# Depthwise convolution split between the matmul and the vector engine, and a bf16 hi/lo broadcast of reciprocals

## The chip, the cores and the metric

One Trainium2 chip, all 8 cores. Each core runs the same program on its own share of the tokens: a batch element has 4096 latent tokens and 256 context tokens, two cores share an element, and each owns 2048 latent tokens. The metric is the device time of the slowest core, in microseconds. PE is TensorE, DVE is VectorE, ACT is ScalarE, POOL is GpSimd.

## The reference, cut to what matters

```
def conv_module(h, w_in, dw_w, dw_b, ln_g, ln_b):          # odd layer
    a, b, g = jnp.split(h @ w_in, 3, axis=-1)
    y = a * jax.nn.sigmoid(b)
    y = conv(y, dw_w, padding 15 on both sides, one filter of 31 taps per channel) + dw_b
    y = jax.nn.silu(layer_norm(y, ln_g, ln_b))
    return y * jax.nn.silu(g)

def diff_attend(q, k, v, lam):                             # even layer, 8 heads, two maps a head
    s = jnp.einsum('mbhqd,mbhkd->mbhqk', q, k).astype(jnp.float32) * (B_QK_DIM ** -0.5)
    p = jax.nn.softmax(s, axis=-1)
    p = p[0] - lam * p[1]
    return jnp.einsum('bhqk,bhkd->bhqd', p.astype(v.dtype), v)
```

The model has two layers of width 2048. The even one runs gated mixing and differential attention, the odd one the convolution module; every layer ends in a projection and a gated residual.

## The kernel before

The program is one function, `build_program`. It records instructions in program order into one queue per engine through `P.op` and `P.dma`, with a `Buf` for each buffer. An instruction waits for the last writer of what it reads, and for the last writer and all readers since of what it writes. The engines run their queues in order. `P.barrier()` between stages makes every engine wait for all. Lines are those of the kernel and of the profile; in a call that spans lines the profile may give a line next to the call's.

**Attention** (`attn_phase`, L743 to L877). For each of 8 heads the 2176 queries of a core are taken in five blocks, four of 512 and one of 128 (`FT`), and for each block there are 34 steps `kt` over 128 keys. A step has two score matmuls of 64 rows (L794, L796) into a pair of PSUM banks, one exponential on ACT over both (L855), and four matmuls with its result: the two value products (L863, L864) and two 32-row sums of the softmax denominators (L865, L867). The scores are issued two steps ahead. After the last step of a block `epilogue` (L800) copies the two products and the denominators out on DVE (L803 to L805), takes now and then a piece of the modulation work (`lazy_step`), and leaves four pieces for steps 3, 8, 13 and 18 of the next block: `stage_0` inverts the denominators on DVE (L809), `stage_a` (L811) broadcasts the first row over 128 partitions with a one-row f32 matmul (L812) and multiplies (L814), `stage_b` does the same for the second (L818, L820), combines both (L822) and squares on ACT (L825), and `stage_c` normalizes (L829 to L838).

**Convolution stage** (L952 to L1063). The 2048 channels go in 16 chunks `cc` of 128, channels on the partitions, tokens along the free dimension. In program order a chunk has:

- on POOL the weight load of the next chunk (`w3load`, L978);
- on DVE 31 diagonal 128x128 matrices, one for each tap (L997), into one of two buffers `dg2`;
- five tiles of tokens, four of 512 and a halo tile of 128. A tile has 48 matmuls (L1012; 32 for the halo) into three of banks 0 to 5, in turn, the sigmoid on ACT (L1016), the product on DVE into the bf16 buffer `glub` (L1020), and the SiLU of the gate (L1023). The halo's product is masked into both ends of `glub` (L1027 to L1033);
- the convolution in four blocks `j4` of 512 tokens. Each is one accumulation of 31 matmuls, diagonal matrix times shifted `glub` (L1045), into bank 6 or 7 in turn. ACT copies it with the bias into `ych`, f32 (L1049), and squares it (L1052). POOL adds the block to `acc_s` (L1055) and its square to `acc_q` (L1058), which give mean and variance later;
- the store of the chunk's `ych` (L1061).

`ych` and `glub` have two buffers each, by the parity of the chunk, and one `Buf` for a whole buffer of 2048 tokens. After the stage, L1073 and on turn `acc_s` and `acc_q` into mean and rstd (first matmul at L1075), normalize, and project out (L922).

Of the kernel before, what the change touches and what calls it, by code (L numbers as in the profile page):

```python
# [7 lines left out]
F32 = mybir.dt.float32  # L8
BF16 = mybir.dt.bfloat16
AF = mybir.ActivationFunctionType  # L10
ALU = mybir.AluOpType
# [6 lines left out]
NOWN = 2048  # L18
# [174 lines left out]
def build_program(debug=False, stop_after=None):  # L193
    nc = bass.Bass("TRN2", target_bir_lowering=False)
    P = Prog(nc)
# [54 lines left out]
    AR = Arena(arena_t[:, :], ARENA_WORDS)  # L250
    pp = [nc.alloc_psum_tensor("pp%d" % i, [128, 2, 512], F32) for i in range(4)]

    def bank(k):
        return pp[k // 2][:, k % 2, :]
    pbuf = [Buf("bank%d" % k) for k in range(8)]
# [5 lines left out]
    onesb = AR.alloc([128], BF16)  # L261
    onesf = AR.alloc([128], F32)
# [17 lines left out]
    dww = AR.alloc([16, 31], F32)  # L280
# [6 lines left out]
    b_const = Buf("const")  # L287
# [12 lines left out]
    for l in range(2):  # L300
# [19 lines left out]
                                          op0=ALU.mult), reads=[b_const], writes=[b_const])  # L320
    P.op("dve", lambda e: e.tensor_tensor(out=lamrow[0:1, 0:64], in0=lamrow[0:1, 0:64], in1=lamrow[0:1, 64:128],
                                          op=ALU.mult), reads=[b_const], writes=[b_const])
    P.op("dve", lambda e: e.tensor_tensor(out=lamrow[0:1, 128:192], in0=lamrow[0:1, 128:192],
                                          in1=lamrow[0:1, 192:256], op=ALU.mult), reads=[b_const], writes=[b_const])
    P.op("dve", lambda e: e.reduce_sum(out=lamtmp[0:1, 0:1], in_=lamrow[0:1, 0:64], axis=mybir.AxisListType.X),
         reads=[b_const], writes=[b_const])
    P.op("dve", lambda e: e.reduce_sum(out=lamtmp[0:1, 1:2], in_=lamrow[0:1, 128:192], axis=mybir.AxisListType.X),
         reads=[b_const], writes=[b_const])
# [414 lines left out]
    def attn_phase():  # L743
# [17 lines left out]
        b_z = pbuf[6]  # L761
        zs = AR.alloc([512], F32)
        b_zs = Buf()
        sctr = [0]
        pctr = [0]

# [33 lines left out]
        def epilogue(hd, qi):  # L800
            i = hd % 2
            t0, n = FT[qi]
            P.op("dve", lambda e: e.tensor_copy(out=o1[:, 0:n], in_=bank(4)[:, 0:n]), reads=[b_o[0]], writes=[b_o1])  # L803
            P.op("dve", lambda e: e.tensor_copy(out=o2[:, 0:n], in_=bank(5)[:, 0:n]), reads=[b_o[1]], writes=[b_o2])
            P.op("dve", lambda e: e.tensor_copy(out=zs[0:64, 0:n], in_=bank(6)[0:64, 0:n]), reads=[b_z], writes=[b_zs])  # L805
            lazy_step(7)

            def stage_0():
                P.op("dve", lambda e: e.reciprocal(out=zs[0:64, 0:n], in_=zs[0:64, 0:n]), reads=[b_zs], writes=[b_zs])  # L809

            def stage_a():  # L811
                P.op("pe", lambda e: e.matmul(bank(7)[:, 0:n], lhsT=onesf[0:1, :], rhs=zs[0:1, 0:n],  # L812
                                              start=True, stop=True), reads=[b_zs, b_const], writes=[pbuf[7]])
                P.op("dve", lambda e: e.tensor_tensor(out=o1[:, 0:n], in0=o1[:, 0:n], in1=bank(7)[:, 0:n],  # L814
                                                      op=ALU.mult), reads=[b_o1, pbuf[7]], writes=[b_o1])

            def stage_b():
                P.op("pe", lambda e: e.matmul(bank(7)[:, 0:n], lhsT=onesf[32:33, :], rhs=zs[32:33, 0:n],  # L818
                                              start=True, stop=True), reads=[b_zs, b_const], writes=[pbuf[7]])
                P.op("dve", lambda e: e.tensor_tensor(out=o2[:, 0:n], in0=o2[:, 0:n], in1=bank(7)[:, 0:n],  # L820
                                                      op=ALU.mult), reads=[b_o2, pbuf[7]], writes=[b_o2])
                P.op("dve", lambda e: e.scalar_tensor_tensor(out=o1[:, 0:n], in0=o2[:, 0:n], scalar=nlam,  # L822
                                                             in1=o1[:, 0:n], op0=ALU.mult, op1=ALU.add),
                     reads=[b_o1, b_o2, b_const], writes=[b_o1])
                P.op("act", lambda e: e.activation(out=osq[:, 0:n], in_=o1[:, 0:n], func=AF.Square),  # L825
                     reads=[b_o1], writes=[b_osq])

            def stage_c():
                P.op("pe", lambda e: e.matmul(bank(7)[:, 0:n], lhsT=onesb, rhs=osq[:, 0:n], start=True, stop=True),  # L829
                     reads=[b_osq, b_const], writes=[pbuf[7]])  # L830
                P.op("act", lambda e: e.activation(out=rs[:, 0:n], in_=bank(7)[:, 0:n], func=AF.Ln,
                                                   bias=epsc, scale=1.0 / 128),
                     reads=[pbuf[7], b_const], writes=[b_rs])
                P.op("act", lambda e: e.activation(out=rs[:, 0:n], in_=rs[:, 0:n], func=AF.Exp, scale=-0.5),
                     reads=[b_rs], writes=[b_rs])
                P.op("dve", lambda e: e.tensor_tensor(out=o1[:, 0:n], in0=o1[:, 0:n], in1=rs[:, 0:n],
                                                      op=ALU.mult), reads=[b_o1, b_rs], writes=[b_o1])
                P.op("dve", lambda e: e.scalar_tensor_tensor(  # L838
                    out=ystg[i][:, t0:t0 + n], in0=o1[:, 0:n], scalar=gon, in1=sbg[i][:, t0:t0 + n],
                    op0=ALU.mult, op1=ALU.mult), reads=[b_o1, b_in[i], b_const], writes=[b_ystg[i]])  # L840
                if qi == len(FT) - 1:
                    P.dma("sp", lambda e: e.dma_start(out=Y_d[8 + hd], in_=ystg[i]),
                          reads=[b_ystg[i]], writes=[b_Y])
            pend.extend([stage_0, stage_a, stage_b, stage_c])
# [119 lines left out]
    b_gh = Buf()  # L964
    sgs = AR.alloc([NOWN], BF16)
    b_sgs = Buf()
    dg2 = [AR.alloc([31, 128], BF16) for _ in range(2)]
    b_dg2 = [Buf() for _ in range(2)]
    ych = [AR.alloc([NOWN], F32) for _ in range(2)]
    b_ych = [Buf() for _ in range(2)]  # L970
    sq5 = [AR.alloc([512], F32) for _ in range(2)]
# [17 lines left out]
    for cc in range(16):  # L989
# [3 lines left out]
        gi = cc % 2  # L993
        dg = dg2[gi]
        b_dg = b_dg2[gi]
        for tap in range(31):
            P.op("dve", lambda e, tap=tap, cc=cc, dg=dg: e.tensor_scalar(  # L997
                out=dg[:, tap, :], in0=identf, scalar1=dww[:, cc, tap:tap + 1], scalar2=None, op0=ALU.mult),
                reads=[b_const], writes=[b_dg])
        for (t0, n) in FT:  # L1000
# [25 lines left out]
            else:  # L1026
# [7 lines left out]
                                                             scalar1=halo[:, 1:2], scalar2=None, op0=ALU.mult),  # L1034
                     reads=[b_gh, b_const], writes=[b_glub[gi]])
        P.dma("sp", lambda e, cc=cc: e.dma_start(out=SG_d[cc], in_=sgs), reads=[b_sgs], writes=[b_SG[cc]])
        yi = cc % 2
        for j4 in range(4):
            pk = 6 + j4 % 2
# [1 line left out]

            def cv(e, j4=j4, pk=pk, gi=gi, dg=dg):
                ins = None
                for tap in range(31):
                    ins = e.matmul(bank(pk), lhsT=dg[:, tap, :], rhs=glub[gi][:, j4 * 512 + tap:j4 * 512 + tap + 512],  # L1045
                                   start=(tap == 0), stop=(tap == 30))
                return ins
            P.op("pe", cv, reads=[b_dg, b_glub[gi]], writes=[pbuf[pk]])
            P.op("act", lambda e, j4=j4, pk=pk, yi=yi, cc=cc: e.activation(  # L1049
                out=ych[yi][:, j4 * 512:(j4 + 1) * 512], in_=bank(pk), func=AF.Identity, bias=dwb[:, cc:cc + 1]),  # L1050
                reads=[pbuf[pk], b_const], writes=[b_ych[yi]])
            P.op("act", lambda e, j4=j4, yi=yi, qi=qi: e.activation(  # L1052
                out=sq5[qi], in_=ych[yi][:, j4 * 512:(j4 + 1) * 512], func=AF.Square),
                reads=[b_ych[yi]], writes=[b_sq5[qi]])
# [163 lines left out]
```

How the kernel before makes its waits and increments, by code:

```python
        def run(e, items):  # L127
            for waits, fn, key, inc in items:
                for k, v in waits:
                    e.wait_ge(sems[k], v)
                if fn is not None:
                    ins = fn(e)
                    ins.then_inc(sems[key], inc)
```

## Time and profile before

| | us |
|---|---|
| two runs | 6347.14 and 6868.61, median 6607.87 |
| the profiled execution | 6346.09 |
| its span, slowest core | 6344.5 |
| spans of the 8 cores | 6315.5 to 6344.5 |
| attention, about | 2082 to 4170 |
| convolution stage, about | 4672 to 5917 |

Rows of the profile read as follows. A group of instructions gives line, engine, operation, output <- input with partitions x elements and type, count, then the busy time in us and the mean duration of one in ns, then the engine's idle time ahead of it and what ended that. The timeline gives start and duration in us, engine, line, operation, count, and in brackets an idle time ahead with its releaser. The chain that ended last is followed backwards from the last instruction and shown in order of time.

### The profile page before, as it was taken

How to read it: one execution, taken by the hardware profiler on the slowest of the kernel's cores; microseconds unless marked ns; L12 is line 12 of the kernel's file. 1: busy time of each engine (PE TensorE's matmuls, PEld its weight loads, DVE VectorE, ACT ScalarE, POOL GpSimd, SP SyncE). 2: the span in 40 equal slices, each digit the busy share in tenths (PEclk: the TensorE clock that was granted, in tenths of full speed). 3: DMA queues.
4: the chain of work that ended last, by engine and by line, in shares of the span. 5: the costliest groups of instructions: out<-in, count | busy, mean ns of one | idle time of the engine just before them, and what ended most of it. 6: DMA issues, size and time to landing. Idle time of an engine off the chain costs nothing.

```text
span 6344.5 us, 70120 instructions; the slowest of 8 cores (6315.5 to 6344.5 us)
## 1 busy us (share of the span) xinstructions
PE 4757.9 (75%) x24322; PEld 1902.0 (30%) x24322; DVE 1430.9 (23%) x2321; ACT 2312.3 (36%) x2988; POOL 277.8 (4%) x232
## 2 busy tenths in 40 slices
PE   0268467879981788888788888849459999999349
PEld 0123223334430122222222222214224444444114
DVE  0332233230014111111111111114321111111543
ACT  0432333231150556566565666610322222222210
POOL 0000000000000000000000000000011111111000
PEclk9779678989985879888797888969679999999679
DMA  7353343343113413321000000046422222221266
GB/s 116 116 125 87 118 108 103 98 122 76 53 38 94 79 27 59 71 41 39 1 25 25 1 25 4 1 115 179 144 44 43 41 43 42 42 40 31 102 162 170
DMA packets 351748, 452.28 MB, mean 71 GB/s; under 512 B 149425, under 2 KB 258226, under 8 KB 339762
## 3 DMA queue, kind: packets, MB, share of 16 engines
q0 software_dynamic: 202272, 130.03, 14.9%
q1 hardware_dynamic: 130130, 283.16, 14.0%
q10 hardware_dynamic: 19008, 34.61, 1.5%
q8 instruction: 209, 3.42, 0.2%
q14 instruction: 129, 1.06, 0.1%
HBM read 473.44 MB, written 104.33 MB: 91 GB/s over the span
## 4 chain that ended last, share of the span: by engine, by line
PE 67%; DMA 12%; ACT 8%; DVE 7%; issue 5%; SPq 0%; DVEq 0%; ACTq 0%; POOL 0%; POOLq 0%
PE pp L1012 10%; PE pp L559 8%; PE pp L1045 7%; PE pp L922 7%; PE pp L863 7%; PE pp L865 7%; PE pp L794 7%; PE pp L624 5%; PE pp L864 5%; DMA arena<-rope_cos 3%; DMA arena<-e_w_in 2%; ACT arena L458 2%; DMA arena<-rope_sin 2%; ACT arena L489 1%; DMA arena<-e_ada_w 1%
## 5 line engine op out<-in xcount | busy, mean ns | idle before, releaser
L855 ACT ACTIVATE arena<-pp 128x1024 bf16<-128x1024 f32 (+1 forms) x1360 | 1201.8, 894 | 466.2 <-PE pp L796 462.9
L559 PE MATMUL pp<-arena 128*128 128x512 bf16 (+1 forms) x3840 | 774.7, 365 | 60.8 <-DMA arena<-e_w_in 60.8
L794 PE MATMUL pp<-arena 64*128 64x512 bf16 (+1 forms) x1360 | 532.4, 392 | 270.6 <-ACT arena L855 217.1
L1012 PE MATMUL pp<-arena 128*128 128x512 bf16 (+1 forms) x3584 | 695.7, 357 | 29.3 <-DMA arena<-o_w_in 29.3
L922 PE MATMUL pp<-arena 128*128 128x512 bf16 x2112 | 459.7, 381 | 258.1 <-DMA arena<-o_w_out 176.4
L863 PE MATMUL pp<-arena 128*128 128x512 bf16 (+1 forms) x1360 | 532.0, 391 | 40.0 <-DVE arena L805 34.8
L796 PE MATMUL pp<-arena 64*128 64x512 bf16 (+1 forms) x1360 | 534.7, 393 | 0.0
L864 PE MATMUL pp<-arena 128*128 128x512 bf16 (+1 forms) x1360 | 534.7, 393 | 0.0
L865 PE MATMUL pp<-arena 128*32 128x512 bf16 (+1 forms) x1360 | 532.9, 392 | 0.0
L867 PE MATMUL pp<-arena 128*32 128x512 bf16 (+1 forms) x1360 | 532.4, 391 | 0.0
L1045 PE MATMUL pp<-arena 128*128 128x512 bf16 x1984 | 466.6, 400 | 79.5 <-DVE arena L1033 79.5
L559 PEld LDWEIGHTS pp<-arena 128*128 128x128 bf16 x3840 | 366.8, 104 | 456.6 <-issue 122.7
L1012 PEld LDWEIGHTS pp<-arena 128*128 128x128 bf16 x3584 | 330.7, 98 | 396.7 <-issue 31.6
L624 PE MATMUL pp<-arena 128*128 128x512 bf16 x1632 | 366.1, 388 | 33.7 <-DMA arena<-e_w_in 33.7
L478 PE MATMUL pp<-arena 128*128 128x128 bf16 x816 | 113.9, 296 | 351.4 <-ACT arena L458 312.8
L922 PEld LDWEIGHTS pp<-arena 128*128 128x128 bf16 x2112 | 207.4, 98 | 510.7 <-issue 264.0
L794 PEld LDWEIGHTS pp<-arena 64*128 64x128 bf16 x1360 | 129.2, 95 | 628.0 <-issue 598.3
L1045 PEld LDWEIGHTS pp<-arena 128*128 128x128 bf16 x1984 | 199.8, 101 | 341.1 <-issue 128.9
L865 PEld LDWEIGHTS pp<-arena 128*32 128x32 bf16 x1360 | 129.4, 95 | 574.9 <-issue 574.9
L1020 DVE TENSOR_TENSOR arena<-pp,arena 128x512 bf16<-128x512 f32 x64 | 44.4, 694 | 906.0 <-ACT arena L1016 906.0
L863 PEld LDWEIGHTS pp<-arena 128*128 128x128 bf16 x1360 | 133.2, 98 | 354.0 <-issue 323.5
L624 PEld LDWEIGHTS pp<-arena 128*128 128x128 bf16 x1632 | 162.4, 100 | 236.2 <-issue 52.5
(127 smaller groups left out, 3748.7 us busy)
## 6 DMA issues: line engine op xcount, KB each, us to landing
arena<-e_w_in POOLq DMA_DIRECT2D x18, 2048.0 KB, 16.4
arena<-xc SPq DMA_DIRECT2D x34, 1024.0 KB, 4.9
arena<-e_ada_w POOLq DMA_DIRECT2D x12, 2048.0 KB, 23.8
arena<-rope_cos SPq DMA_DIRECT2D x96, 256.0 KB, 3.1
arena<-rope_sin SPq DMA_DIRECT2D x96, 256.0 KB, 2.7
arena<-o_ada_w POOLq DMA_DIRECT2D x12, 2048.0 KB, 14.2
arena<-o_w_in POOLq DMA_DIRECT2D x48, 512.0 KB, 7.0
arena<-xc SPq DMA_DIRECT2D x68, 256.0 KB, 3.7
```

Of the source, the lines that this page charges most:

```text
L559: ins = e.matmul(bank(pk)[:, 0:n], lhsT=wt[:, c, hh * 128:(hh + 1) * 128], rhs=hT[:, c, t0:t0 + n], start=(c == 0), stop=(c == 15))
L624: ins = e.matmul(bank(pk), lhsT=hT[:, c, t * 128:(t + 1) * 128], rhs=wt[:, c, :], start=(c == 0), stop=(c == 15))
L794: e.matmul(pp[si][:, 0, 0:n], lhsT=kT[i][0:64, kt * 128:(kt + 1) * 128], rhs=qT[i][0:64, t0:t0 + n], start=True, stop=True)
L796: return e.matmul(pp[si][:, 1, 0:n], lhsT=kT[i][64:128, kt * 128:(kt + 1) * 128], rhs=qT[i][64:128, t0:t0 + n], start=True, stop=True)
L855: P.op("act", lambda e, si=si, pi=pi, n=n: e.activation(out=pT[pi][:, :, 0:n], in_=pp[si][:, :, 0:n], func=AF.Exp, scale=0.125), reads=[b_ ...
L863: e.matmul(bank(4)[:, 0:n], lhsT=vh[i][:, kt, :], rhs=pT[pi][:, 0, 0:n], start=st, stop=sp_)
L864: e.matmul(bank(5)[:, 0:n], lhsT=vh[i][:, kt, :], rhs=pT[pi][:, 1, 0:n], start=st, stop=sp_)
L865: e.matmul(bank(6)[0:32, 0:n], lhsT=onesb[:, 0:32], rhs=pT[pi][:, 0, 0:n], start=st, stop=sp_, tile_position=(0, 0))
L867: return e.matmul(bank(6)[32:64, 0:n], lhsT=onesb[:, 0:32], rhs=pT[pi][:, 1, 0:n], start=st, stop=sp_, tile_position=(0, 32))
L922: ins = e.matmul(bank(pk), lhsT=hT[:, c, t * 128:(t + 1) * 128], rhs=wt[:, c, :], start=(c == 0), stop=(c == 15))
L1012: ins = e.matmul(bank(pk)[:, 0:n], lhsT=wt[:, c, k3 * 128:(k3 + 1) * 128], rhs=hT[:, c, t0:t0 + n], start=(c == 0), stop=(c == 15))
L1045: ins = e.matmul(bank(pk), lhsT=dg[:, tap, :], rhs=glub[gi][:, j4 * 512 + tap:j4 * 512 + tap + 512], start=(tap == 0), stop=(tap == 30))
```

## The change

In attention the inverted denominators are copied to bf16 (`zh`), the rest is kept in bf16 too (`zl`), and each broadcast becomes two one-row bf16 matmuls that add in PSUM. In the convolution stage PE does 11 of the 31 taps. The other 20 are done on DVE over the whole chunk of 2048 tokens, tap by tap, into an f32 sum `dacc`, with one buffer. POOL adds `dacc` to `ych` for each block, between ACT's copy and ACT's square. Only 11 diagonal matrices are written.

```
             def stage_0():
                 (reciprocal of zs, as before)
+                P.op("dve", lambda e: e.tensor_copy(out=zh[0:64, 0:n], in_=zs[0:64, 0:n]), ...)
+                P.op("dve", lambda e: e.tensor_tensor(out=zl[0:64, 0:n], in0=zs[0:64, 0:n], in1=zh[0:64, 0:n],
+                                                      op=ALU.subtract), ...)
+
+            def zbc(row):
+                def f(e):
+                    e.matmul(bank(7)[:, 0:n], lhsT=onesb[row:row + 1, :], rhs=zh[row:row + 1, 0:n],
+                             start=True, stop=False)
+                    return e.matmul(bank(7)[:, 0:n], lhsT=onesb[row:row + 1, :], rhs=zl[row:row + 1, 0:n],
+                                    start=False, stop=True)
+                return f
 
             def stage_a():
-                P.op("pe", lambda e: e.matmul(bank(7)[:, 0:n], lhsT=onesf[0:1, :], rhs=zs[0:1, 0:n],
-                                              start=True, stop=True), reads=[b_zs, b_const], writes=[pbuf[7]])
+                P.op("pe", zbc(0), reads=[b_zh, b_zl, b_const], writes=[pbuf[7]])
             (stage_b the same with row 32)
...
-    dg2 = [AR.alloc([31, 128], BF16) for _ in range(2)]
+    NPE = 11
+    dg2 = [AR.alloc([NPE, 128], BF16) for _ in range(2)]
+    dacc = AR.alloc([NOWN], F32)
+    b_dacc = Buf()
...
-        for tap in range(31):
+        for tap in range(NPE):
             (diagonal matrix of the tap, L997)
...
         (store of sgs)
+        P.op("dve", lambda e, cc=cc, gi=gi: e.tensor_scalar(
+            out=dacc, in0=glub[gi][:, NPE:NPE + NOWN], scalar1=dww[:, cc, NPE:NPE + 1], scalar2=None, op0=ALU.mult),
+            reads=[b_glub[gi], b_const], writes=[b_dacc])
+        for tap in range(NPE + 1, 31):
+            P.op("dve", lambda e, cc=cc, gi=gi, tap=tap: e.scalar_tensor_tensor(
+                out=dacc, in0=glub[gi][:, tap:tap + NOWN], scalar=dww[:, cc, tap:tap + 1], in1=dacc,
+                op0=ALU.mult, op1=ALU.add), reads=[b_glub[gi], b_const, b_dacc], writes=[b_dacc])
...
             def cv(e, j4=j4, pk=pk, gi=gi, dg=dg):
-                for tap in range(31):
+                for tap in range(NPE):
                     (matmul, L1045)
             (ACT: ych block = bank + bias, L1049)
+            P.op("pool", lambda e, j4=j4, yi=yi: e.tensor_tensor(
+                out=ych[yi][:, j4 * 512:(j4 + 1) * 512], in0=ych[yi][:, j4 * 512:(j4 + 1) * 512],
+                in1=dacc[:, j4 * 512:(j4 + 1) * 512], op=ALU.add), reads=[b_ych[yi], b_dacc], writes=[b_ych[yi]])
             (ACT: square, L1052)
```

## Rows read from the trace of the kernel before

**Rows 1.** The page: busy time by engine, and the chain by engine.
```profile
PE 4757.9 (75%) x24322; PEld 1902.0 (30%) x24322; DVE 1430.9 (23%) x2321; ACT 2312.3 (36%) x2988; POOL 277.8 (4%) x232
...
PE 67%; DMA 12%; ACT 8%; DVE 7%; issue 5%; SPq 0%; DVEq 0%; ACTq 0%; POOL 0%; POOLq 0%
```

**Rows 2.** The chain in order of time, convolution stage: start, us, what.
```profile
4722.35 29.16 PE pp L1045 x124
...
4983.46 41.45 PE pp L1012 x192
...
5882.53 29.34 PE pp L1045 x124
```

**Rows 3.** Timeline of one chunk's convolution: start, us, engine, line, what.
```profile
4953.91 14.03 DVE L997 TENSOR_SCALAR arena<-arena 128x128 bf16<-128x128 f32 x31
...
4954.15 29.31 PE L1045 MATMUL pp<-arena 128*128 128x512 bf16 x124 [4.97 <-DVE arena L1033]
...
4963.50 0.69 ACT L1049 ACTIVATE arena<-pp,arena 128x512 f32<-128x512 f32 x1 [10.58 <-PE pp L1045]
...
4964.40 1.26 POOL L1055 TENSOR_TENSOR arena<-arena 128x512 f32<-128x512 f32 x1 [38.29 <-ACT arena L1049]
4965.80 1.26 POOL L1058 TENSOR_TENSOR arena<-arena 128x512 f32<-128x512 f32 x1
```

**Rows 4.** Windows: all of attention; a head's narrow block; one full-width block.
```profile
2082.00:4170.00 2088.00, 1789.29 (x9447) 506.75 (x9447) 317.74 (x424) 1269.64 (x1487) 15.98 (x14) 0.83 0.14 29
...
2578.00:2616.00 38.00, 32.93 (x271) 14.07 (x269) 8.93 (x11) 14.87 (x38) 1.14 (x1) 0.57 0.35 56
...
3457.00:3510.00 53.00, 45.02 (x204) 10.98 (x203) 8.79 (x9) 35.00 (x37) 0.00 (x0) 0.90 0.04 11
```
A row gives the stretch and its length, then busy us (and count) of PE, PEld, DVE, ACT and POOL, the granted clock, the DMA share and GB/s.

**Rows 5.** Timeline of attention, at five places.
```profile
2389.28 0.58 PE L794 MATMUL pp<-arena 64*128 64x512 bf16 x1 [2.31 <-ACT arena L855]
...
2389.83 0.61 PE L863 MATMUL pp<-arena 128*128 128x512 bf16 x1
...
2430.41 1.12 PE L812 MATMUL pp<-arena 1*128 1x512 f32 x2
2431.47 0.39 PE L794 MATMUL pp<-arena 64*128 64x512 bf16 x1
...
2431.79 0.39 PE L863 MATMUL pp<-arena 128*128 128x512 bf16 x1
...
2433.20 1.02 ACT L855 ACTIVATE arena<-pp 128x1024 bf16<-128x1024 f32 x1 [0.16 <-PE pp L796]
...
2595.86 2.07 PE L818 MATMUL pp<-arena 1*128 1x512 f32 x2
...
3624.22 3.35 DVE L809 RECIPROCAL arena<-arena 64x512 f32<-64x512 f32 x1
...
3631.03 1.22 PE L812 MATMUL pp<-arena 1*128 1x512 f32 x1
```

**Rows 6.** Groups by line and form on DVE.
```profile
L997 DVE TENSOR_SCALAR arena<-arena 128x128 bf16<-128x128 f32 x496 | 175.9, 355 | 54.3 <-DVE arena L997 2.8 <-ACT arena L489 0.7
...
L604 DVE TENSOR_TENSOR arena<-arena 128x512 f32<-128x512 bf16 x96 | 66.5, 693 | 428.5 <-DMA arena<-rope_sin 212.9 <-ACT arena L590 204.0 <-ACT arena L600 7.5
...
L822 DVE SCALAR_TENSOR_TENSOR arena<-arena 128x512 f32<-128x512 f32 x32 | 24.0, 751 | 3.4
...
L668 DVE SCALAR_TENSOR_TENSOR arena<-arena 128x1024 bf16<-128x1024 f32 x17 | 21.8, 1284 | 1.8
...
L711 DVE TENSOR_TENSOR arena<-arena 128x2176 bf16<-128x2176 bf16 x8 | 10.3, 1292 | 54.8 <-DMA arena<-AG_s 54.8
...
L382 DVE TENSOR_SCALAR arena<-arena 128x128 f32<-128x128 f32 x32 | 9.1, 285 | 40.1 <-PE pp L385 27.8 <-ACT arena L389 12.3
```

**Rows 7.** Timeline behind the last chunk, and the window where the last projection begins.
```profile
5917.66 2.04 PE L1075 MATMUL pp<-arena 128*128 128x512 f32 x2 [5.80 <-DMA YC_s<-arena]
...
6115.00:6119.00 4.00, 3.50 (x9) 1.33 (x10) 0.00 (x0) 0.00 (x0) 0.00 (x0) 0.50 1.24 204
```

More of the change, by code:

```diff
@@ L763, in attn_phase @@
         b_zs = Buf()
+        zh = AR.alloc([512], BF16)
+        zl = AR.alloc([512], BF16)
+        b_zh, b_zl = Buf(), Buf()
         sctr = [0]
@@ L809, in stage_0 @@
                 P.op("dve", lambda e: e.reciprocal(out=zs[0:64, 0:n], in_=zs[0:64, 0:n]), reads=[b_zs], writes=[b_zs])
+                P.op("dve", lambda e: e.tensor_copy(out=zh[0:64, 0:n], in_=zs[0:64, 0:n]), reads=[b_zs], writes=[b_zh])
+                P.op("dve", lambda e: e.tensor_tensor(out=zl[0:64, 0:n], in0=zs[0:64, 0:n], in1=zh[0:64, 0:n],
+                                                      op=ALU.subtract), reads=[b_zs, b_zh], writes=[b_zl])
+            def zbc(row):
[5 more added lines that the diff above has]
+                return f
             def stage_a():
-                P.op("pe", lambda e: e.matmul(bank(7)[:, 0:n], lhsT=onesf[0:1, :], rhs=zs[0:1, 0:n],
-                                              start=True, stop=True), reads=[b_zs, b_const], writes=[pbuf[7]])
+                P.op("pe", zbc(0), reads=[b_zh, b_zl, b_const], writes=[pbuf[7]])
                 P.op("dve", lambda e: e.tensor_tensor(out=o1[:, 0:n], in0=o1[:, 0:n], in1=bank(7)[:, 0:n],
@@ L817, in stage_b @@
             def stage_b():
-                P.op("pe", lambda e: e.matmul(bank(7)[:, 0:n], lhsT=onesf[32:33, :], rhs=zs[32:33, 0:n],
-                                              start=True, stop=True), reads=[b_zs, b_const], writes=[pbuf[7]])
+                P.op("pe", zbc(32), reads=[b_zh, b_zl, b_const], writes=[pbuf[7]])
                 P.op("dve", lambda e: e.tensor_tensor(out=o2[:, 0:n], in0=o2[:, 0:n], in1=bank(7)[:, 0:n],
@@ L1043, in cv @@
                 ins = None
-                for tap in range(31):
+                for tap in range(NPE):
                     ins = e.matmul(bank(pk), lhsT=dg[:, tap, :], rhs=glub[gi][:, j4 * 512 + tap:j4 * 512 + tap + 512],
-                                   start=(tap == 0), stop=(tap == 30))
+                                   start=(tap == 0), stop=(tap == NPE - 1))
                 return ins
```

## The prediction

> **What bounds the kernel now.** I read the page first: the matmul engine is busy for 75% of the 6344.5 us and the vector engine for 23% [rows 1]. That looks like an offer to move work from PE to DVE, but a share over the whole span says nothing about one stage, so I went to the chain that ended last. It is PE for 67% of the span [rows 1], so what counts is whether the two stages that the change touches are on it, and with what.
>
> In the convolution stage the chain in order of time is strictly PE and repeats by chunk: 41.45 us of projection (L1012), a gap, some 29.3 us of convolution (L1045) [rows 2]. From the first L1045 piece at 4722.35 to the last at 5882.53 there are 15 periods, so one is (5882.53 - 4722.35)/15 = 77.35 us, of which 29.3 are convolution and 48.0 the rest: four full projection tiles, the short halo tile, and a wait for the last glu write of the halo at L1033. In the timeline of one chunk [rows 3] the convolved block goes to ACT (L1049, L1052), and POOL adds it up at L1055 and its square at L1058, 1.26 us each and 1.40 from start to start. DVE writes its 31 diagonal matrices in 14.03 us right behind L1033.
>
> In attention PE is busy 1789 of 2088 us at a mean granted clock of 0.83 [rows 4]. In a step of the loop ACT's exponential takes 1.02 us and then waits 0.16 for PE, so a step is 1.18 us and PE sets the pace [rows 5].
>
> **What the convolution edit takes off PE.** 31 taps become 11, so 20 x 4 = 80 of 124 matmuls of a chunk go. At 29.3/124 = 0.236 us each that is 18.9 us per chunk, 302 us over 16. This is the offer. DVE also loses 20 diagonal writes at 0.453 us (14.03/31), 9.1 us, which were hidden behind PE anyway.
>
> **What it puts on DVE.** One tensor_scalar and 19 scalar_tensor_tensor over 128x2048, each reading the sum that the one before wrote. No row of before has this form at this width, so I bound it. The nearest rows: scalar_tensor_tensor on f32 with a per-partition scalar takes 751 ns at 512 wide (L822) and 1284 ns at 1024 (L668); 533 ns for 512 more, so 1284 + 2 x 533 = 2350 ns at 2048 [rows 6]. A bf16 operand beside an f32 one doesn't help: L604, a product without a scalar that mixes them, still takes 693 ns for 512, no double rate. From below, the all-bf16 multiply of L711 does 2176 elements in 1292 ns; from above, four pieces of 512 would cost 4 x 751 = 3.0 us. I take 2.35, because the rows nearest in form lie on one line. A DVE instruction that follows another costs 0.10 us on top: a diagonal write takes 0.355 [rows 6] but 14.03/31 = 0.453 from start to start [rows 3]. So the chain is 20 x 2.45 = 49.0 us per chunk.
>
> For its first instruction, bf16 in and f32 out, L997 (f32 in, bf16 out, 355 ns for 128) stands against L382 (f32 to f32, 285 ns for 128): with mixed types the row shows no fast mode, hence 2.35. The Trainium skill, "VectorE: DVE Perf Modes", section "The perf-mode tier table (the rule you actually need)", gives a tensor_scalar between SBUF operands at least double rate, 1227 ns at 2048 for f32; by it the sum would be 16 x 1.1 = 18 us less. L997 does not agree with that rule for mixed types; I go by the row.
>
> **What becomes of the overlap.** Could the 49 us lie beside PE, with 77 us per chunk? By the order of the queues, no. Let zero be the start of a chunk's convolution. The DVE chain starts at about the same time, since both need the last glu write (L1033). PE does block 0 and block 1 (11 x 0.236 = 2.6 us each). Block 2 reuses bank 6, which ACT's L1049 for block 0 frees at once. Then ACT's next instruction, the square of block 0, must wait for the new POOL add, and this for the whole DVE chain. Behind the square in ACT's queue is L1049 of block 1, which alone frees bank 7; block 3 on PE needs bank 7, and everything of the next chunk is behind block 3 in PE's queue. So PE stops at 7.8 us and the loop becomes serial:
> DVE chain ends at 49.0 - 0.3 = 48.7 (the DVE instruction that follows the glu write starts 0.24 before PE [rows 3]); POOL add and then the POOL sum at L1055, which also reads the block before ACT may write the same buffer again: 0.2 + 1.40 + 1.26 [rows 3] gives 51.6; L1049 of block 1 (0.69) gives 52.4; PE starts block 3 at 52.5. Block 3 is 2.6 us at full clock. PE has stood still for 45 us, and after such stops the granted clock is 0.50 for the first 4 us (the window where the last projection begins after a stage with little PE work [rows 7]), which costs half of 3.4 us or so, 1.7. Then 48.0 to the next convolution as now. Sum: 52.5 + 2.6 + 1.7 + 48.0 = 104.8 us against 77.35.
>
> That is 27.45 x 15 = 412 us more. The last chunk has no projection behind it: today the next PE work (L1075) starts 5917.66 - 5882.53 = 35.1 us after its convolution starts, 5.80 of them for the copy-out and the store of YC [rows 7]. Then block 3's add is done three rounds of ACT and POOL later; a round is L1049, add, L1055 and L1058, of which the POOL part alone is 3 x 1.40 = 4.2, so 48.9 + 3 x 4.2 + 1.3 = 62.8, and with the store some 5 us later 68: 33 us more. Together +445 us.
>
> Nothing else in the stage is late: POOL's weight load for the next chunk sits behind these adds, at about 66 us, and has 90 us until its projection starts; DVE's 11 diagonals (5.0 us) end at 54, and the first glu write of the next chunk can't come before the first projection tile is done, at 57 + 10.
>
> **The reciprocal edit.** Two one-row f32 matmuls per block of queries become four bf16 ones. At full clock L812 holds PE from 2430.41 to 2431.47, 1.06 us [rows 5]. A bf16 512-wide slot between unlike neighbours is 0.32 (L794 at 2431.47, L863 at 2431.79), one behind its like 0.236 as in the convolution, so some 0.55 for the pair: 0.5 saved. It happens in 3 full-width blocks x 2 x 8 heads = 48 places: 25 us. The fourth full-width block of a head is finished during the 128-wide steps, mostly at half clock (0.57 [rows 4]); there the two passes took 2.07 (L818 at 2595.86) and a bf16 pair, at 0.55 a slot from L794 at 2389.28 to L863, takes 1.1: about 1.0 x 16 = 16 us. For the 16 narrow ones I add 2 us. All of it is on the path, because PE paces the loop, and at L818 ACT waits in its queue for the result. The two added DVE instructions (64x512, at most 0.69 + 0.1 each) follow the reciprocal at L809; at the tightest place, in the narrow steps, it ends at 3627.57 and L812 starts at 3631.03 [rows 5], so 1.6 us is covered; with no cover it would be 1.6 x 40 = 63 us. Sum: 43 us gained. Ends: 0 if ACT takes it all back; from the other side see the fourth rival.
>
> **Sum.** The profiled execution took 6346.1 us, 1.6 more than its span. 6346.1 + 445 - 43 = 6748 us, 6.4% slower. The two runs shown are 6347.1 and 6868.6, their median 6607.9; the profiled one is like the first, and I forecast an execution like it.
>
> **Rivals.**
> First, not slower: ACT and PE are not held by the chain (the square waits, but bank 7 comes free). For it speaks only that DVE has room: 49.0 + 5.0 + 4 us is under 77. Then PE runs block 3 and two projection tiles, and tile 2 waits for the banks of tile 0, whose glu write sits behind chain and diagonals: it starts at 54.5, and the rest of the projection, 48.0 less two tiles of 41.45/4, is 27.3, so the next convolution comes at 81.8. That is 4.5 x 15 + 33 - 43 = +58, 6404 us, within 2%. It decides if block 3 starts before the chain ends. Against it: L1052 follows L1049 in ACT's queue and reads what the add writes. 3%.
> Second, DVE runs the chain at the rate of L711: 20 x 1.39 = 27.8, so 21.2 x 16 = 339 less: 6409 us. Even then a period is 83.6; only a chain under 49.0 - 27.45 = 21.6 us, 1.08 us an instruction, would break even. Against: L604 and L822. 3%.
> Third, the 45 us stops leave the clock low for longer: if the whole projection but the first 3.4 us ran at half, 20 us a chunk, 300 more: 7050. In attention's narrow steps such long stretches exist (0.57 over 38 us [rows 4]), but there PE is only partly fed; in the dense projection after the thin stage the clock was back within 4 us [rows 7]. 5%.
> Fourth, shorter pauses in attention keep the clock up: a full-width block shows 0.90 over 53 us, so a fifth of it at half clock [rows 4]. If that went, 32 x 53 x 0.2 / 2 = 170 us: 6580. Against: the clock was low after a pause of only 2.31 us too (L794 at 2389.28, with its slot of 0.55 [rows 5]), and the edit shortens such pauses by 0.5 us. 5%.
>
> **Numbers.** The forecast has 84%. The range is 6650 to 6930: below, it takes in part of the fourth rival and the cheap first instruction; above, a DVE instruction between 2.35 and the 3.0 of four pieces (0.65 x 20 x 16 = 208 more). A measurement of this kernel tells about 2% from no change. Faster by over 2%: 0.01; within 2% (the first two rivals): 0.06; slower: 0.93.
>
> **What would show it.** Right: the new DVE group shows 304 instructions at about 2350 ns; PE idles some 45 us per chunk before its fourth block, released by ACT's copy-out of block 1; POOL's wait in front of the add is put down to DVE; convolution starts come 105 us apart; DVE is busy for some 16 x (47 - 7) = 640 us more than now; f32 one-row matmuls are gone and attention is some 43 us shorter. Wrong: a period under 85 us, or an accumulate instruction under 1.5 us.

## The result, and the profile after

The changed kernel is slower: the ratio to the kernel before is 1.0651, 95% interval 1.0628 to 1.0673. The forecast was 6748/6346.1 = 1.0633. That ratio compares 6767.2 to 6770.0 us with 6347.1 to 6365.9 us: in most runs of either kernel the cores of one die or of both are some per cent slower at a lower granted clock, so ratios and times below are of the runs without that, and rows are of a core without it. The median over all 13 runs is 6931.3 us, 1.3 us above the range I gave. All rows of after are of core 2, unless another is named (its span is 6725.5 us), and differences are taken against core 2 of before (6315.6 us).

First the chain of the profile's page, by engine and by line; it answers to [rows 1] (the second line is cut by the page itself):

```profile
PE 57%; DVE 18%; DMA 11%; ACT 7%; issue 5%; POOL 1%; DVEq 0%; SPq 0%; ACTq 0%; POOLq 0%
DVE arena L1056 11%; PE pp L1027 10%; PE pp L559 7%; PE pp L934 7%; PE pp L875 7%; PE pp L797 7%; PE pp L877 7%; PE pp L624 5%; PE pp L876 4%; DMA arena<-rope_cos 2%; DMA arena<-e_w_in 2%; DMA arena<-rope_sin 2%; ACT arena L458 2%; ACT aren
```

The new accumulate (L1056) leads the list and the convolution on PE (now L1067) has left it. The timeline of one chunk's convolution shows how; it answers to [rows 3]:

```profile
4764.61 8.61 PE L1067 MATMUL pp<-arena 128*128 128x512 bf16 x33 [4.96 <-DVE arena L1048]
4764.64 1.29 DVE L1052 TENSOR_SCALAR arena<-arena 128x2048 f32<-128x2048 bf16 x1 [0.18 <-DVE arena L1048]
4766.03 7.26 DVE L1056 SCALAR_TENSOR_TENSOR arena<-arena 128x2048 f32<-128x2048 bf16 x3
4768.56 0.69 ACT L1071 ACTIVATE arena<-pp,arena 128x512 f32<-128x512 f32 x1 [5.18 <-PE pp L1067]
4773.77 39.18 DVE L1056 SCALAR_TENSOR_TENSOR arena<-arena 128x2048 f32<-128x2048 bf16 x16 [0.47 <-DVE arena L1056]
4812.86 13.70 DVE L1012 TENSOR_SCALAR arena<-arena 128x128 bf16<-128x128 f32 x11
4813.10 1.25 POOL L1074 TENSOR_TENSOR arena<-arena 128x512 f32<-128x512 f32 x1 [73.54 <-DVE arena L1056]
4814.44 0.63 ACT L1077 ACTIVATE arena<-arena 128x512 f32<-128x512 f32 x1 [45.20 <-POOL arena L1074]
4814.49 1.26 POOL L1080 TENSOR_TENSOR arena<-arena 128x512 f32<-128x512 f32 x1
...
4815.90 0.69 ACT L1071 ACTIVATE arena<-pp,arena 128x512 f32<-128x512 f32 x1 [0.83 <-POOL arena L1080]
4816.74 4.85 PE L1067 MATMUL pp<-arena 128*128 128x512 bf16 x11 [43.51 <-ACT arena L1071]
```

PE does three blocks (33 matmuls) and stands still for 43.51 us. The releasers in brackets name the path: chain (L1056), POOL's addition (L1074), POOL's sum (L1080), ACT's copy-out of block 1 (L1071), block 3. ACT waits 45.20 us in front of its square (L1077).

The timeline again, at the first chunk's convolution, the last one's, and what follows it:

```profile
4660.03 2.29 PE L1067 MATMUL pp<-arena 128*128 128x512 bf16 x5 [4.97 <-DVE arena L1048]
...
6231.75 4.58 PE L1067 MATMUL pp<-arena 128*128 128x512 bf16 x13 [4.96 <-DVE arena L1048]
...
6298.06 2.05 PE L1100 MATMUL pp<-arena 128*128 128x512 f32 x2 [10.68 <-DMA YC_s<-arena]
```

The 15 periods between the two convolutions are (6231.75 - 4660.03)/15 = 104.78 us each; the forecast was 104.8. Behind the last chunk the next PE work comes 66.3 us after the convolution's start instead of 35.1 [rows 2, 7]. Groups by form, answering to [rows 6]:

```profile
L1056 DVE SCALAR_TENSOR_TENSOR arena<-arena 128x2048 f32<-128x2048 bf16 x304 | 714.8, 2351 | 33.5 <-DVE arena L1056 2.3
...
L1012 DVE TENSOR_SCALAR arena<-arena 128x128 bf16<-128x128 f32 x176 | 196.5, 1117 | 18.2 <-ACT arena L489 0.7 <-DVE arena L1012 0.5
...
L1052 DVE TENSOR_SCALAR arena<-arena 128x2048 f32<-128x2048 bf16 x16 | 20.6, 1286 | 2.8 <-DVE arena L1048 2.6
```

The accumulate takes 2351 ns (forecast 2350). Its first instruction (L1052) takes 1286 and not 2350. And the diagonals, the same instruction as before, went from a mean of 355 to 1117 ns, to which I come back. DVE is busy for 797 us more (1429.3 to 2226.1 on core 2) and not 640: the chain adds 735, but the diagonals, 176 instead of 496, add 21 where I took off 112.

In attention the pair of bf16 matmuls holds PE for 3479.05 - 3478.52 = 0.53 us instead of 1.06 [rows 5], and a full-width block has a granted clock of 0.88 where [rows 4] had 0.90. The window row of such a block, read as those of [rows 4]:

```profile
3445.00:3500.00 55.00, 46.93 (x209) 10.95 (x209) 10.02 (x12) 36.27 (x38) 0.00 (x0) 0.88 0.00 1
```

In the timeline L819 and L821 are the high and the low part, and L797 is the matmul behind them:

```profile
3478.52 0.38 PE L819 MATMUL pp<-arena 1*128 1x512 bf16 x1
3478.74 0.37 PE L821 MATMUL pp<-arena 1*128 1x512 bf16 x1
3479.05 0.39 PE L797 MATMUL pp<-arena 64*128 64x512 bf16 x1
```

By stages, core 2, before and after: attention from first to last exponential 2070.2 and 2047.1 us (-23); convolution stage from first projection matmul to last convolution matmul 1238.5 and 1677.3 (+439); from there to the end 433.0 and 438.5 (+5).

These add up to +421, while the spans of core 2 differ by 410. Most of the rest lies ahead of attention, in code that is the same in both: the first exponential comes at 2068.5 us before and at 2059.9 after. In the four executions of before, after, `recip_only` and `conv_only` this point of core 2 lies between 2059.9 and 2091.6 us. So a stage can be compared to two or three microseconds here, the total of one core only to some tens.

### The profile page after: what moved, and what is told of

Its sections match the earlier page's. It is cut to its first block, busy times and chain, and to the rows that moved or that the text cites. A ratio compares the mean times of both kernels' runs of the same rounds, so it can differ in the third digit from the quotient of the medians.

```text
span 6908.3 us, 67800 instructions; the slowest of 8 cores (6725.5 to 6908.3 us)
## 1 busy us (share of the span) xinstructions
PE 4649.8 (67%) x23042; PEld 1808.5 (26%) x23042; DVE 2226.2 (32%) x2401; ACT 2312.0 (33%) x2988; POOL 356.4 (5%) x296
## 4 chain that ended last, share of the span: by engine, by line
PE 57%; DVE 18%; DMA 11%; ACT 7%; issue 5%; POOL 1%; DVEq 0%; SPq 0%; ACTq 0%; POOLq 0%
PE pp L1027 11%; DVE arena L1056 10%; PE pp L934 7%; PE pp L559 7%; PE pp L875 7%; PE pp L797 6%; PE pp L877 6%; PE pp L624 5%; PE pp L876 4%; DMA arena<-rope_cos 3%; DMA arena<-rope_sin 2%; DMA arena<-e_w_in 2%; ACT arena L458 1%; ACT arena L489 1%; DMA arena<-e_ada_w 1%
## 5 line engine op out<-in xcount | busy, mean ns | idle before, releaser
L1027 PE MATMUL pp<-arena 128*128 128x512 bf16 (+1 forms) x3584 | 803.7, 394 | 29.9 <-DMA arena<-o_w_in 29.9
L559 PE MATMUL pp<-arena 128*128 128x512 bf16 (+1 forms) x3840 | 771.6, 364 | 61.3 <-DMA arena<-e_w_in 61.3
L1067 PE MATMUL pp<-arena 128*128 128x512 bf16 x704 | 232.6, 507 | 746.5 <-ACT arena L1071 670.9
L1056 DVE SCALAR_TENSOR_TENSOR arena<-arena 128x2048 f32<-128x2048 bf16 x304 | 714.8, 2351 | 33.5 <-DVE arena L1056 2.3
L797 PE MATMUL pp<-arena 64*128 64x512 bf16 (+1 forms) x1360 | 537.5, 395 | 269.4 <-ACT arena L867 217.3
L934 PE MATMUL pp<-arena 128*128 128x512 bf16 x2112 | 507.2, 409 | 257.1 <-DMA arena<-o_w_out 177.4
L875 PE MATMUL pp<-arena 128*128 128x512 bf16 (+1 forms) x1360 | 539.1, 396 | 40.3 <-DVE arena L808 34.8
L876 PE MATMUL pp<-arena 128*128 128x512 bf16 (+1 forms) x1360 | 538.1, 396 | 0.0
L559 PEld LDWEIGHTS pp<-arena 128*128 128x128 bf16 x3840 | 367.1, 104 | 453.3 <-issue 117.3
L1027 PEld LDWEIGHTS pp<-arena 128*128 128x128 bf16 x3584 | 359.4, 106 | 479.7 <-issue 373.8
L624 PE MATMUL pp<-arena 128*128 128x512 bf16 x1632 | 366.3, 389 | 35.4 <-DMA arena<-e_w_in 35.4
L934 PEld LDWEIGHTS pp<-arena 128*128 128x128 bf16 x2112 | 218.5, 104 | 546.6 <-issue 419.0
L1067 PEld LDWEIGHTS pp<-arena 128*128 128x128 bf16 x704 | 83.4, 122 | 887.1 <-issue 876.3
L1077 ACT ACTIVATE arena<-arena 128x512 f32<-128x512 f32 x64 | 40.3, 630 | 799.4 <-POOL arena L1074 799.4
L797 PEld LDWEIGHTS pp<-arena 64*128 64x128 bf16 x1360 | 129.3, 95 | 602.8 <-issue 573.3
L1035 DVE TENSOR_TENSOR arena<-pp,arena 128x512 bf16<-128x512 f32 x64 | 44.4, 694 | 711.9 <-ACT arena L1031 569.0
```

Of the source, the lines that this page charges most:

```text
L559: ins = e.matmul(bank(pk)[:, 0:n], lhsT=wt[:, c, hh * 128:(hh + 1) * 128], rhs=hT[:, c, t0:t0 + n], start=(c == 0), stop=(c == 15))
L624: ins = e.matmul(bank(pk), lhsT=hT[:, c, t * 128:(t + 1) * 128], rhs=wt[:, c, :], start=(c == 0), stop=(c == 15))
L797: e.matmul(pp[si][:, 0, 0:n], lhsT=kT[i][0:64, kt * 128:(kt + 1) * 128], rhs=qT[i][0:64, t0:t0 + n], start=True, stop=True)
L875: e.matmul(bank(4)[:, 0:n], lhsT=vh[i][:, kt, :], rhs=pT[pi][:, 0, 0:n], start=st, stop=sp_)
L876: e.matmul(bank(5)[:, 0:n], lhsT=vh[i][:, kt, :], rhs=pT[pi][:, 1, 0:n], start=st, stop=sp_)
L934: ins = e.matmul(bank(pk), lhsT=hT[:, c, t * 128:(t + 1) * 128], rhs=wt[:, c, :], start=(c == 0), stop=(c == 15))
```

## The experiments

**Each edit alone.** `recip_only` is the kernel before with the attention part of the diff, `conv_only` the kernel before with the convolution part.

> The kernel before with the reciprocal edit alone. In the changed kernel the attention stage, first to last exponential, is 2047.1 us on core 2 against 2070.2 before, 23 us less and not the 43 forecast, while its share at half clock rose from 0.33 to 0.35. Theory: that is the edit's own doing, so alone it gives the same 22 to 25 us in attention and nothing elsewhere, 6346 - 24 = 6322 us, a ratio of 0.996, with the same share of 0.35. Rival: the half-clock stretches fall where they do by chance of the execution; then the share is back near 0.33 and the gain is near 43 us, ratio 0.993.

> The convolution edit alone, with the f32 broadcasts of before. Theory: the two edits don't touch; the convolution stage from first projection matmul to last convolution matmul is 1677 us as in the changed kernel (1239 before), the rest as before: 6346 + 438 + 5 = 6789 us, ratio 1.070. Rival: the stages share something over the clock or over memory; then it is off by more than 10 us.

`recip_only`: 6322.7 and 6322.9 us beside 6346.7 to 6355.8 of before, 24 to 33 less. Attention is 2046.9 us on core 2 (23 less), the share at half clock (granted clock 0.50, which is 1.2 GHz) 0.351, the convolution stage unchanged (77.37 us a chunk). `conv_only`: ratio 1.0703 (1.0672 to 1.0734), 6795.1 us; attention 2072.5, convolution stage 1678.8, 104.82 us a chunk. The edits don't touch: 23 off in attention, some 440 on in the convolution stage. The half-clock share of attention is the reciprocal edit's own doing: 0.331 in before and in `conv_only`, 0.351 in `recip_only` and 0.352 in the changed kernel.

**Is it the wait or the work?** `no_add` drops the handing over, so the output lacks 20 taps:

```
-            P.op("pool", lambda e, j4=j4, yi=yi: e.tensor_tensor(
-                out=ych[yi][:, j4 * 512:(j4 + 1) * 512], in0=ych[yi][:, j4 * 512:(j4 + 1) * 512],
-                in1=dacc[:, j4 * 512:(j4 + 1) * 512], op=ALU.add), reads=[b_ych[yi], b_dacc], writes=[b_ych[yi]])
```

> The changed kernel without the POOL addition of the DVE sum to the convolved block; the 20 DVE taps are still computed but left out of the output. Theory: what makes a chunk 104.8 us is the chain's end passed on by the POOL addition to ACT's square and from there to bank 7. Without it PE runs on into the next projection until tile 2 needs the banks whose product waits on DVE behind the chain: 81.8 us per chunk, stage 48.7 + 15 x 81.8 + 10 = 1286 us, total some 6380 us. Rival: DVE's in-order queue alone makes the loop serial; then a chunk stays at 105 us and the total at 6760.

On core 2 a chunk fell from 104.8 to 88.8 us (stage 1393.6, span 6476.8). The rival, that DVE's queue alone makes 105, falls. But 88.8 is 7 above my 81.8, and the span is nearly 100 us above the 6380 expected. The timeline says why:

```profile
4839.69 53.11 DVE L1056 SCALAR_TENSOR_TENSOR arena<-arena 128x2048 f32<-128x2048 bf16 x19
...
4844.23 1.39 POOL L1077 TENSOR_TENSOR arena<-arena 128x512 f32<-128x512 f32 x1 [48.91 <-ACT arena L1071]
4845.76 3.13 POOL L1080 TENSOR_TENSOR arena<-arena 128x512 f32<-128x512 f32 x1
...
4849.03 3.13 POOL L1077 TENSOR_TENSOR arena<-arena 128x512 f32<-128x512 f32 x1
...
4897.74 24.42 PE L1027 MATMUL pp<-arena 128*128 128x512 bf16 x128 [26.59 <-DVE arena L1035]
```

19 accumulates take 53.11 us where they take 19 x 2.45 = 46.6 in the changed kernel. POOL's sums, freed from waiting, now run beside them and take 3.13 us instead of 1.26. Sorted by overlap, the accumulates that touch a POOL addition last 3078 ns on average (144 of them), the others 2351 (160). Here DVE and POOL slow each other, and both read two SBUF tensors. PE's wait of 26.59 us before projection tile 2 ends with the product (L1035) behind the chain, as the prediction's first rival had it.

**Taking the wait apart, not the work.** `adds_late` gives each block its own Buf and issues POOL's additions and ACT's squares after all four blocks:

```
-    b_ych = [Buf() for _ in range(2)]
+    b_ych = [[Buf() for _ in range(4)] for _ in range(2)]
...
         for j4 in range(4):
             (convolution, copy-out)
+        for j4 in range(4):
+            (POOL addition)
+        for j4 in range(4):
+            (square, both sums)
```

> The changed kernel with a Buf for each block of the convolved chunk, and POOL additions and squares issued after all four blocks. PE no longer waits for bank 7. Left is ACT's queue: the next chunk's first sigmoid stands behind the squares, which wait for the DVE chain (48.2 us) and for POOL's sums. Theory: sigmoid at about 60.4 us, product at 61.8, then 27.3 to the next convolution, 89 to 91 us per chunk, total some 6500. POOL adds nothing beside the chain, so its instructions stay at 2351 ns. Rival (any wait for the chain costs the same, wherever it stands): 105 us.

The total of its one execution, 6903 us, can't be compared; the convolution stage is read on core 4. There a chunk is 92.1 us in the mean, a little over the 89 to 91 expected and far from the rival's 105. The accumulates stay at 2351 ns. The wait has moved to where it was expected:

```profile
4970.33 11.73 PE L1066 MATMUL pp<-arena 128*128 128x512 bf16 x44 [4.97 <-DVE arena L1048]
...
5018.40 4.92 POOL L1074 TENSOR_TENSOR arena<-arena 128x512 f32<-128x512 f32 x4 [86.12 <-DVE arena L1056]
5019.75 0.63 ACT L1080 ACTIVATE arena<-arena 128x512 f32<-128x512 f32 x1 [36.90 <-POOL arena L1074]
...
5029.44 0.58 ACT L1031 ACTIVATE arena<-pp 128x512 f32<-128x512 f32 x1
...
5032.40 24.41 PE L1027 MATMUL pp<-arena 128*128 128x512 bf16 x128 [29.62 <-DVE arena L1035]
```

The next chunk's sigmoid (L1031) stands behind the squares, and PE's tile 2 starts 5032.40 - 4970.33 = 62.1 us after the convolution did. With 27.3 for the rest that makes 89.4; this chunk took 91.5. My sum had no term for the clock, and behind the stop PE's granted clock is 0.50 until 5036.0.

**Fewer taps on DVE, same order.** `taps17` is the changed kernel with `NPE = 17`.

> The changed kernel with 17 taps on PE and 14 on DVE. Theory of the serial loop: a chunk is the chain of 14 x 2.45 = 34.3 less 0.3, 3.8 for POOL, ACT and bank 7, a block of 17 x 0.236 = 4.0, 1.7 for the clock and 48.0 for the rest, 91.5 us; total 6764 - 13.3 x 16 = 6551 us, still slower than before. Rival: PE and DVE overlap and only DVE's queue is late; then a chunk is about 42.5 + 27.3 = 69.8 us and the kernel is faster than before, 6200 us.

6548.6 us against 6551; a chunk is 91.63 against 91.5. The path is the serial one of 20 taps with 14 put in: with this order every tap moved to DVE costs 2.45 us and gives back 0.24, since three of its four blocks are hidden under the wait.

**Overlapping the chain.** `spread13` and `spread17` issue the chain of a chunk in pieces among the next chunk's products, so that neither ACT's nor DVE's queue holds PE for long; additions, squares and sums of a chunk come one chunk later. The diagonals of the next chunk go ahead of the chain.

```
+    todo = []
+    def some(k):
+        for _ in range(k):
+            if todo:
+                todo.pop(0)()
...
             if not is_halo:
+                some(SLICES[t0 // 512])            # 13 taps: (6, 4, 4, 4); 17 taps: (5, 3, 3, 3)
                 (product of the tile, L1020)
             else:
+                some(99)
+                if cc > 0:
+                    adds(cc - 1)
...
+        if cc + 1 < 16:
+            diags(cc + 1)
+        todo.extend(chain(cc))
         (four blocks: convolution, copy-out)
+        if cc > 0:
+            sums(cc - 1)
```

> The changed kernel with 13 taps on PE and 18 on DVE, and DVE's chain taken apart: 6, 4, 4 and 4 of its instructions ahead of the four products of the next chunk, its additions, squares and sums one chunk later. By the durations of the changed kernel alone PE's part is 52 x 0.236 + 48.0 = 60.3 us per chunk and DVE's 1.4 + 17 x 2.45 + 5.9 + 4 = 53: total some 6100. Theory from the run without the addition, where the chain beside POOL took 3190 ns an instruction and POOL 3130: 12 POOL instructions a chunk cost DVE some 10 us, and the diagonals some more; DVE then sets the period, 65 to 70 us, and the total is 6170 to 6250.

> The same with 17 taps on PE and 14 on DVE (5, 3, 3, 3). PE's part 68 x 0.236 + 48.0 = 64.1 us, DVE's 1.4 + 13 x 2.45 + 7.7 + 4 = 45, with POOL beside it up to 59. Theory: PE sets the period, 64 to 66 us, and the total is 6130 to 6160, less than spread13 though PE has 16 more matmuls a chunk. Rival (no contention in this order): spread13 is 4 us a chunk, 60 us in all, faster than this.

`spread17`: 6165.5 us, just above the 6130 to 6160 expected, a chunk 64.9. `spread13`, read in the convolution stage of core 2: 63.2 us a chunk, not 65 to 70. So my expectation that contention would make 13 taps slower than 17 was wrong: the contention is there (68 accumulates that touch POOL at 2919 ns, 204 at 2350) but costs 68 x 0.57 = 39 us over the stage, not some 10 a chunk, and is mostly hidden: DVE itself waits some 9 us a chunk for ACT's sigmoid in front of its products, so DVE doesn't set this period.

**Attention: the pauses and the clock.** `attn_late`, on top of the reciprocal edit:

```
             def stage_b():
                 (second broadcast, product, combination)
+            def stage_b2():
                 (ACT: square)
             def stage_c():
                 (PE: matmul with onesb)
+            def stage_c2():
                 (ACT: logarithm, exponential; DVE)
-            pend.extend([stage_0, stage_a, stage_b, stage_c])
+            pend.extend([stage_0, stage_a, stage_b, stage_b2, stage_c, stage_c2])
...
-            if kt in (3, 8, 13, 18):
+            if kt in (3, 8, 12, 17, 18, 20):
```

> The reciprocal edit alone (2046 us of attention, 0.351 of it at half clock), with ACT's square and its logarithm issued some steps after the vector and matrix work they wait for (six pieces at steps 3, 8, 12, 17, 18, 20 instead of four). Theory: attention gained 24 and not 43 us because ACT's waits in its queue pause PE (3.4 us behind L818, 2.6 behind L829) and each pause brings a stretch at half clock, whose length moved against the edit. With the pauses gone a full block loses about 6.5 us of waiting and most of the 12 us at half clock: attention near 1750 us, share below 0.2, total near 6020. Rival: the clock doesn't hang on these pauses; then the share stays at 0.35, attention loses some 200 us and the total is near 6110.

6000.8 and 6009.2 us, ratio 0.9457 (0.9417 to 0.9498). Attention is 1724 us on core 5 instead of 2046, and its share at half clock 0.212 instead of 0.351. PE's pauses of over 0.6 us in attention add up to 70 us instead of 282; those behind the second broadcast and behind L829's matmul are gone from every full-width block. A stretch inside a full-width block now reads, against 0.88 and 0.90 above:

```profile
2640.00:2690.00 50.00, 49.59 (x306) 14.09 (x305) 10.04 (x13) 41.20 (x43) 1.15 (x1) 1.00 0.27 43
```

**A smaller dose.** `hi_only` is `recip_only` without the low part: one matmul a broadcast, the reciprocals rounded to bf16.

> The reciprocal edit alone without its low part: one one-row bf16 matmul for each broadcast, the reciprocals rounded to bf16. It measures a slot in attention: 0.22 us at 48 places and 0.54 at 16, 19 us less than 2046 if all of it is on the path. Theory: as with the edit itself, less than that shows, since the share at half clock (0.351) moves too; rival: the full 19 us, with the share unchanged.

Attention is 2037.4 to 2040.5 us on cores 0 to 3, 6 to 10 less than in `recip_only` and not 19. The share is 0.352 to 0.354. It stands in the table below.

**Both improvements.** `best13` is `spread13` with `attn_late`'s pieces.

> The spread chain with 13 taps on PE together with ACT's later instructions in attention. The two stages are apart, so the gains should add: attention 1724 us as in the run with ACT's part later, convolution stage 1012 us as on core 2 of the spread run with 13 taps, some 30 to 45 us more at the stage's end for the last chunk's chain: 6001 - 227 + 40 = 5815 us, ratio 0.917. If the low clock of that run hid a wait in the convolution stage, it is nearer to the 17-tap version, 5840.

5833.0 and 5836.3 us, beside 6353.1 to 6372.1 of before on the same chip, a ratio of 0.917 by the means of two and of four runs, as expected (0.917). Attention 1724, convolution stage 1014 (63.4 a chunk), the last chunk's chain and what is behind it 48 us more than before. It is faster than either kernel by over 8%, and it keeps all arithmetic of the changed kernel but for two taps that went back to PE.

## Why the prediction was right in the convolution, half right in attention, and too narrow in its range

**The convolution, +445 forecast, +444 on core 2** (439 + 5). Every link of the loop is in the timeline. In the mean of the 15 periods the chain ends 48.1 us after the convolution's start (48.7 forecast), block 3 starts at 51.9 (52.5) and takes 4.5 (4.3), and the rest is 48.4 (48.0), together 104.8. The chunk shown above is one of the longer ones, 105.4. `no_add` and `adds_late` moved the wait where the queue order says it goes, and `taps17` scaled it. That the sum is right to 0.1 us is luck, since errors of about 1 us each way cancelled:

The first instruction took 1.29 us and not 2.35. I had put L997's mean of 355 ns beside L382's 285 and read "no fast mode with mixed types", against the Trainium skill's table. That mean mixes two populations. The line's own view of the kernel before shows it:

```profile
L997 DVE TENSOR_SCALAR arena<-arena x496: 278/286/1981, 4644.8 to 5819.4; 128x128 bf16<-128x128 f32 x166
```

The median is 286 ns, just L382's, and sorted by overlap in the trace the mean is 296 ns for the 457 writes that touch no POOL addition and 1042 for the 39 that do. So a mixed single-source instruction runs here as fast as L382's of one type, and 1286 ns for 2048 columns is little over half of the accumulate's 2351; the row that seemed to refute the page was contention. The Trainium skill, "VectorE: DVE Perf Modes", section "The perf-mode tier table (the rule you actually need)", gives 1227 ns for a tensor_scalar on f32 at 2048 columns; the trace agrees with 1286.

The 0.10 us from one DVE instruction to the next was read from the same mixed row and is right all the same: accumulates start 2.46 us apart at 2.351 each.

The other errors go the other way, about 1 us together: the chain starts 0.3 us later than I had it (with PE's first matmul, not 0.24 ahead), block 3 takes 0.2 more and the rest 0.4 more. The clock is in these: block 3 takes 3.81 to 4.85 us, as more or less of it is at half clock.

The diagonals, forecast to end at 54 us after the start, ended at 61.9 (4826.56), because 165 of the 176 diagonal writes ran beside POOL's additions, at 1149 ns in the mean. The cover that I had named, the first projection tile, hid it: the first product came at 68.4.

**The reciprocal edit, -43 forecast, -23 or -24 measured.** The term that failed is "3 full-width blocks x 2 x 8 heads = 48 places: 25 us". The starts of the exponentials and the stretches of granted clock on core 2, added up by kind of block (us; in brackets what of it is at half clock):

```
blocks of 8 heads           before           recip_only       hi_only          attn_late (core 5)
first, 512 wide             424.1 (136.6)    421.4 (134.4)    420.8 (135.3)     372.7 ( 92.5)
other three, 512 wide      1311.3 (252.6)   1307.0 (307.2)   1306.3 (314.0)    1070.2 ( 37.5)
narrow, 128 wide            334.8 (295.3)    318.5 (277.6)    310.3 (267.1)     281.3 (235.7)
```

In the narrow blocks the forecast of 16 us came in full (16.3). In the other three full-width ones, 48 places, it didn't: 4.3 us instead of 25. Yet at the edited places the time did go: the step behind L812 fell from 2.23 to 1.72 us and the one behind L818 from 6.42 to 5.88, in the mean of those blocks, 0.5 each as forecast. It came back in other steps, which the edit doesn't touch: the fourth and fifth step of a block went from 2.71 to 3.02 us and from 1.40 to 1.62, the step behind L829 from 4.83 to 5.03, one five steps later from 1.20 to 1.37. That is 55 us more at half clock; a step at half clock takes 2.05 us instead of 1.18, so by an estimate 55 us hold 27 such steps and cost 27 x 0.87 = 23 us, and 25 - 4.3 = 20.7 are missing. `hi_only` repeats it in small: 8.2 us in the narrow blocks, as its slots of 0.54 would have it, 0.7 in the full-width ones.

Where the 55 us are can be read: behind the second broadcast (L818, in the edited kernel L819 and L821) half clock lasts 6.8 us in all 24 of these blocks instead of in 16 (3.4 us in the others), and the first steps of a block have a stretch of 3.4 us in 18 blocks instead of 10. The pauses themselves are as long as before, on core 2 of before and of `recip_only`:

```profile
3513.00 0.37 PE L794 MATMUL pp<-arena 64*128 64x512 bf16 x1 [3.43 <-ACT arena L855]
...
3520.53 0.58 PE L797 MATMUL pp<-arena 64*128 64x512 bf16 x1 [3.43 <-ACT arena L867]
```

So it was also wrong to say, as my fourth rival did, that the edit shortens such pauses by 0.5 us: in the mean they are 3.45 and 3.43 us behind the second broadcast, 2.56 and 2.56 behind L829, and all pauses of over 0.6 us in attention add up to 281.6 us in both kernels. What got shorter is PE's work ahead of the pause. That the pauses bring the half-clock stretches is shown by `attn_late`: same matmuls, no pause at these two places, and of 307 us at half clock 37.5 are left. Why less work ahead of an equal pause brings more half clock stays open: it is reproducible (`recip_only`, the changed kernel and `hi_only` have it), and no run tells the reason.

**The total and the range.** For an execution like the profiled one the forecast was 0.3% off (6748 against 6767.2 to 6770.0), in part by luck: the convolution was right, 20 us of gain were missing in attention, and the kernel before came out up to 20 us longer in other runs than the 6346.1 I started from. The step that failed is the range. It ended at 6930, and the median of the 13 runs is 6931.3. I forecast "an execution like" the faster of two that lay 8% apart (6347 and 6869), and made the range of costs of the kernel alone; the spread between executions of one kernel had no term in it, which puts it at nothing. The runs showed in its place: 6767 to 7165 us for the changed kernel, so that the median lies 163 us above the 6768 us to which the forecast applies. (6.4% in the prediction's sum is 6.3%.)

**The rivals.** The first (no wait behind the chain) and second (fast DVE) are refuted by the timeline. The third fell too: the fifteen full-width parts of a projection that follow a convolution take 41.45 to 42.07 us on the chain, against 41.45 before. The fourth didn't come with this edit, since the clock went the other way. What lies in it is larger than the 170 us I gave it: with the pauses gone, attention is 322 us shorter than with the edit alone, of which 212 are PE's pauses themselves (281.6 us to 69.9).

## What to carry to other kernels

Before work moves to an idle engine, follow who hands the result back and what stands behind the waiting instruction in each in-order queue: here an engine that was busy for 23% became the bound of the stage because one ACT square stood between it and a PSUM bank, and 18 of the same 20 taps, issued in pieces one chunk later, make the stage shorter than it was before the change. Read the median and the extremes of a group before its mean is used as a price; and where an engine is at half clock, look for the pauses ahead of it before counting what an edit saves in matmuls.

## What the runs showed of the hardware that I had not expected

DVE and POOL slow each other. An accumulate of 2048 columns with two SBUF inputs takes 2351 ns alone and 3.17 us with POOL additions all along it (`no_add`), an addition of 512 columns on POOL 1.26 us alone and 3.13 beside it. The ends suggest that each waits for the other in turn: in `no_add` an addition ends at 4848.89, 1.12 us behind the accumulate that was running when it started, and the next accumulate ends 2.15 us behind the addition. A diagonal write (one SBUF input, 128 columns) takes 0.29 us alone and 1.1 to 1.3 beside the POOL addition, which then stays at 1.26. In the chunk of the result each of the ten that run beside an addition ends 0.08 or 0.09 us behind its end, as if it waits until POOL is done. Two masked writes of 15 columns show the same in `best13` (core 4), and they are on the path to the next convolution:

```profile
4826.23 4.91 POOL L1026 TENSOR_TENSOR arena<-arena 128x512 f32<-128x512 f32 x4 [12.80 <-DVE arena L1012]
...
4830.02 1.16 DVE L1098 TENSOR_SCALAR arena<-arena 128x15 bf16<-128x15 f32 x1
4831.11 1.25 POOL L1039 TENSOR_TENSOR arena<-arena 128x512 f32<-128x512 f32 x1
4831.29 1.11 DVE L1101 TENSOR_SCALAR arena<-arena 128x15 bf16<-128x15 f32 x1
...
4832.55 2.72 PE L1115 MATMUL pp<-arena 128*128 128x512 bf16 x6 [6.76 <-DVE arena L1101]
```

They take 1.1 us instead of 0.24 (L1030 and L1033 before), and PE's wait is 6.76 instead of 4.97 [rows 3]. By an estimate from these two, `best13` has about 1.8 us a chunk to gain by moving POOL's additions; no run tried it. The Trainium skill, "GPSIMD Engine Reference", section "Key points", says that GpSimd shares its SBUF interfaces with VectorE, with contention for DVE instructions in a 2-port mode or with two SBUF inputs; both kinds are in these rows, the accumulates with two SBUF inputs, and the diagonal and masked writes with one and at the fast rate.
